# Scan products by row tiles of one head, and products of constants where TensorE waits

## The edit

`arn` becomes compact: for each direction and chunk two vectors of 64 tokens, without the zero halves and the head axis, three tiles of their own. The products that read it take 64 rows of one head each (rows 0 to 63, or 64 to 127) in place of 128 rows, and alternate between the heads. The Gram products go by direction and head in place of by `y` and direction; the evictions follow. The second LoRA products also take 64 rows each. GpSimd's clearing of `arn`, and the waits for it, go. Six places get products of constants (`idle_products`), whose results are not used.

```diff
-        pair_cols = area("pair_cols", [P, 6, P])
+        pair_cols = area("pair_cols", [P, 4, P])
...
-        arn = [tiles_of(f"arn{n}", NDIR, NCH, 2, 2, C)[:] for n in range(2)]
-        arn.append(x_tok[:].rearrange("p g (c y h s) -> p g c y h s", c=NCH, y=2, h=2))
+        arn = [tiles_of(f"arn{n}", NDIR, NCH, 2, C)[:] for n in range(3)]
...
-                    sp.wait_ge(states_out, KT - 2)
                     sp.dma_start(x_tok[:], x_rows).then_inc(rows_in, 16)
...
+            def idle_products(count, b):
+                for _ in range(count):
+                    mm(ps[:, b, 0:P], ones, ones, start=True, stop=True, skip_group_check=True)
...
             first_columns(BATCH - 1)
+            idle_products(24, 7)
...
-                mm(bank(b), pair_cols[:, 2 * f + n, :], lora[:, f, :], start=True, stop=True).then_inc(projected, 1)
+                mm(bank(b), pair_cols[head(n), f, :], lora[head(n), f, :], start=True, stop=True).then_inc(projected, 1)
...
-                for y_ in range(2):
-                    for n in range(NDIR):
-                        for c in range(NCH):
-                            last = mm(ps[:, 2 + 2 * y_ + n, wide(c)], both_vectors(q, n, c),
-                                      arn[q % 3][:, n, c, y_].rearrange("p h s -> p (h s)"), start=True, stop=True)
-                        last.then_inc(gram, 1)
+                for n in range(NDIR):
+                    for c in range(NCH):
+                        for h in range(2):
+                            last = mm(ps[:, 2 + 2 * n + h, wide(c)], both_vectors(q, n, c)[head(h)],
+                                      arn[q % 3][head(h), n, c].rearrange("p y s -> p (y s)"), start=True, stop=True)
+                    last.then_inc(gram, 1)
...
                 pe.wait_ge(start_in, q + 1)
+                pe.wait_ge(gram_in, 4 * q + 3)
...
             def from_state(p, j):
-                for n, h in lanes:
-                    c = chunk(n, j)
-                    last = mm(ps[solved_rows(c), h, x_col], arn[p % 3][:, n, c, 0, h, :], states[:, j, n, :],
-                              start=False, stop=True, skip_group_check=True)
+                for h in range(2):
+                    for n in range(NDIR):
+                        c = chunk(n, j)
+                        last = mm(ps[solved_rows(c), h, x_col], arn[p % 3][head(h), n, c, 0, :], states[head(h), j, n, :],
+                                  start=False, stop=True, skip_group_check=True)
...
             def next_state(p, j):
-                for h in range(2):
-                    for n in range(NDIR):
-                        c = chunk(n, j)
+                for n in range(NDIR):
+                    c = chunk(n, j)
+                    for h in range(2):
                         last = mm(ps[head(h), n, s_col], kb[:, n, c, head(h)], vu[:, n, c, h, :], start=False, stop=True,
...
             def outputs(p):
-                for h in range(2):
-                    for j in range(1, CPS):
-                        for n in range(NDIR):
-                            c = chunk(n, j)
-                            last = mm(ps[head(h), c % 2, cell(c)], states[:, j, n, :], arn[p % 3][:, n, c, 1, h, :],
+                for j in range(1, CPS):
+                    for n in range(NDIR):
+                        c = chunk(n, j)
+                        for h in range(2):
+                            last = mm(ps[head(h), c % 2, cell(c)], states[head(h), j, n, :], arn[p % 3][head(h), n, c, 1, :],
...
             lora_rates(0, (7, 1))
+            idle_products(38, 5)
...
-            for I in range(2):
-                turn(I)
+            pe.wait_ge(gated, KT)
+            idle_products(16, 6)
+            turn(0)
+            idle_products(20, 5)
+            turn(1)
...
-            for I in range(2, 4):
-                turn(I)
+            idle_products(12, 1)
+            turn(2)
+            idle_products(18, 5)
+            turn(3)
...
             gate_rows(3, 6)
+            idle_products(34, 3)
             turn_own(1, 0)
+            idle_products(14, 3)
...
-                if r < 3 and n == 0:
-                    dve.wait_ge(cleared, 3 + r)
...
-                for h, (lo, hi) in enumerate(halves):
-                    own(V.tensor_tensor(a[lo:hi, n, :, 0, h, :], chunks(t_kk[lo:hi]), chunks(s_exc[n][lo:hi]), ALU.mult))
-                    last = V.tensor_tensor(a[lo:hi, n, :, 1, h, :], chunks(r_all[lo:hi, r, :]), chunks(s_inc[n][lo:hi]), ALU.mult)
+                own(V.tensor_tensor(a[:, n, :, 0], chunks(t_kk), chunks(s_exc[n]), ALU.mult))
+                last = V.tensor_tensor(a[:, n, :, 1], chunks(r_all[:, r, :]), chunks(s_inc[n]), ALU.mult)
...
-                    dve.wait_ge(gram, 4 * q + 2 * y_ + n + 1)
+                    dve.wait_ge(gram, 2 * q + n + 1)
...
-            dve.wait_ge(cleared, 3)
...
-            G.memset(arn[0], 0.0).then_inc(cleared, 1)
...
-            for n in range(1, 3):
-                G.memset(arn[n], 0.0).then_inc(cleared, 1)
```

More of the change, by code:

```diff
@@ L689, in _ @@
             chunk = lambda n, j: j if n == 0 else CPS - 1 - j
-            lanes = [(n, h) for n in range(NDIR) for h in range(2)]
             head = lambda h: slice(h * C, (h + 1) * C)
@@ L707, in key_scales @@
                 for x in range(2):
-                    last = mm(ps[:, 6 + x, 0:HT], pair_cols[:, 4 + x, :], key_inv[:], start=True, stop=True)
+                    last = mm(ps[:, 6 + x, 0:HT], pair_cols[:, 2 + x, :], key_inv[:], start=True, stop=True)
                 last.then_inc(key_mm, 1)
             def second_lora(b, f, n):
-                mm(bank(b), pair_cols[:, 2 * f + n, :], lora[:, f, :], start=True, stop=True).then_inc(projected, 1)
+                mm(bank(b), pair_cols[head(n), f, :], lora[head(n), f, :], start=True, stop=True).then_inc(projected, 1)
             def lora_rates(r, banks=(6, 7)):
@@ L1276, in _ @@
             turn_group(GROUPS - 1)
-            pe.wait_ge(cleared, 6)
+            pe.wait_ge(cleared, 3)
             own_rows(P_DOWN1, FT, f_hi, f_lo, 0, lambda p: pe.wait_ge(ff_ready, FT + p // 2 + 1))
@@ L1836, in products @@
                         V.tensor_copy(pend[:, r % 3, 1, j:j + 1], by_step[:, CPS - 1 - j, 0:1])
-                for h, (lo, hi) in enumerate(halves):
-                    own(V.tensor_tensor(a[lo:hi, n, :, 0, h, :], chunks(t_kk[lo:hi]), chunks(s_exc[n][lo:hi]), ALU.mult))
-                    last = V.tensor_tensor(a[lo:hi, n, :, 1, h, :], chunks(r_all[lo:hi, r, :]), chunks(s_inc[n][lo:hi]), ALU.mult)
-                    if not h:
-                        own(last)
+                own(V.tensor_tensor(a[:, n, :, 0], chunks(t_kk), chunks(s_exc[n]), ALU.mult))
+                last = V.tensor_tensor(a[:, n, :, 1], chunks(r_all[:, r, :]), chunks(s_inc[n]), ALU.mult)
                 if n:
@@ L1872, in part @@
                 def part(y_, n):
-                    dve.wait_ge(gram, 4 * q + 2 * y_ + n + 1)
-                    msk = ct[:, K_GM + n * P + y_ * C:K_GM + n * P + (y_ + 1) * C].unsqueeze(1).broadcast_to([P, 2 * NCH, C])
-                    V.tensor_tensor(gx[q % 2][:, y_, n].rearrange("p c h s -> p (c h) s"),
-                                    ps[:, 2 + 2 * y_ + n, :].rearrange("p (e s) -> p e s", e=2 * NCH), msk, ALU.mult).then_inc(gram_in, 1)
+                    dve.wait_ge(gram, 2 * q + n + 1)
+                    msk = ct[:, K_GM + n * P + y_ * C:K_GM + n * P + (y_ + 1) * C].unsqueeze(1).unsqueeze(1).broadcast_to([P, 2, NCH, C])
+                    V.tensor_tensor(gx[q % 2][:, y_, n].rearrange("p c h s -> p h c s"),
+                                    ps[:, 2 + 2 * n:4 + 2 * n, :].rearrange("p h (c y s) -> p h c y s", c=NCH, y=2)[:, :, :, y_], msk,
+                                    ALU.mult).then_inc(gram_in, 1)
                 part(0, 0)
@@ L2237, in systems_across @@
                     pool.wait_ge(next_mm, LEVELS * q)
-                else:
-                    pool.wait_ge(cleared, 5)
                 for g in range(4):
@@ L2356 @@
     proj_w = arr(rw_rkv)[0][[1, 0, 2]].reshape(3 * KT, P, D)
-    pair_w = np.zeros((KT, P, 6, P), np.float32)
+    pair_w = np.zeros((KT, P, 4, P), np.float32)
     for f, w in enumerate((rw_wB, rw_aB)):
@@ L2361 @@
         for n in range(NDIR):
-            pair_w[:, n * C:(n + 1) * C, 2 * f + n] = w[n].transpose(1, 0, 2)
+            pair_w[:, n * C:(n + 1) * C, f] = w[n].transpose(1, 0, 2)
     sel_w = np.zeros((P, KT, C), np.float32)
@@ L2367 @@
             for half in range(2):
-                pair_w[m, half * C + 2 * m + h, 4 + half, h * HEAD:(h + 1) * HEAD] = 1.0
+                pair_w[m, half * C + 2 * m + h, 2 + half, h * HEAD:(h + 1) * HEAD] = 1.0
     gate_w = arr(rw_gB)[0].reshape(P, KT, P).transpose(1, 0, 2)
```

## The computation

```python
def step(S, inp):
    r_t, w_t, k_t, v_t, a_t, b_t = inp
    sa = jnp.einsum('bhij,bhj->bhi', S, a_t)
    S = S * w_t[:, :, None, :] + sa[..., None] * b_t[:, :, None, :] + v_t[..., None] * k_t[:, :, None, :]
    return S, jnp.einsum('bhij,bhj->bhi', S, r_t)
...
y = (_wkv_scan(r4, dec4[0], kd4[0], v4, -kk, kk * a4[0], reverse=False)
     + _wkv_scan(r4, dec4[1], kd4[1], v4, -kk, kk * a4[1], reverse=True))
...
x = x + g_m * _rmsnorm(out, ng[1])
h = _rmsnorm(x, ng[2]) * (1 + sc_m) + sh_m
f = _conv_ffn(h, P['ffn_up'][l], P['ffn_conv_w'][l], P['ffn_conv_b'][l], P['ffn_down'][l])
```

## The kernel as it stood

| | us |
|---|---|
| median of 3 runs | 925.5 |
| all runs | 959.49, 925.22, 925.5 |
| the profiled execution | 926.35 |
| its span, slowest core | 923.7 |
| PE busy | 773.6 (84%) |
| VectorE busy | 532.8 (58%) |
| ScalarE busy | 451.7 (49%) |
| GpSimd busy | 130.2 (14%) |

### One profiled run, no edit

How to read it: one execution, slowest core, us unless ns; L and a number is a source line. 1 busy time by engine, 2 the same in 40 slices (tenths; PEclk the granted TensorE clock), 3 DMA queues, 4 the chain that set the end, 5 groups by cost and what they waited for, 6 DMA issues and landing times.

```text
span 923.7 us, 22384 instructions; the slowest of 8 cores (910.7 to 924.3 us)
## 1 busy us (share of the span) xinstructions
PE 773.6 (84%) x9670; PEld 604.2 (65%) x9670; DVE 532.8 (58%) x1002; ACT 451.7 (49%) x826; POOL 130.2 (14%) x182
## 2 busy tenths in 40 slices
PE   3699985688898888978895999999996858488896
PEld 1399964376566665756674999999884735355453
DVE  0387846445364544644335777776444654579995
ACT  1455442433444434542435555555445645578874
POOL 0000014422414324131000000000001332000000
PEclk9899997889899979999898899999997988799998
DMA  8997441624526345353142455555664552479970
GB/s 263 331 322 225 138 136 53 214 98 153 201 98 204 106 149 187 111 190 131 60 140 69 139 183 184 181 184 183 202 188 150 176 170 71 146 242 292 316 229 12
DMA packets 37826, 157.72 MB, mean 171 GB/s; under 512 B 4448, under 2 KB 6304, under 8 KB 31200
## 3 DMA queue, kind: packets, MB, share of 16 engines
q1 hardware_dynamic: 37728, 156.29, 51.9%
HBM read 155.85 MB, written 0.26 MB: 169 GB/s over the span
## 4 chain that ended last, share of the span: by engine, by line
PE 40%; ACT 8%; DVE 7%; issue 2%; POOLq 0%; POOL 0%; ACTq 0%; DVEq 0%
PE ps L1104 6%; PE ps L1142 5%; PE ps L1143 5%; PE ps L1144 5%; PE ps L1204 4%; ACT split_w L1289 3%; PE ps L1271 3%; PE ps L962 2%; DVE split_w L1693 2%; PE ps L612 1%; PE ps L949 1%; PE ps L908 1%; ACT squares L1523 1%; PE ps L1235 1%; PE ps L1157 1%
## 5 line engine op out<-in xcount | busy, mean ns | idle before, releaser
L1693 DVE TENSOR_TENSOR split_w<-raw_w,split_w 128x1024 fp32r<-128x1024 f32 x143 | 175.3, 1239 | 59.3 <-ACT split_w L1289 58.6
L1289 ACT ACTIVATE split_w<-raw_w 128x1024 fp32r<-128x1024 f32 x149 | 155.5, 1052 | 53.0 <-PE ps L1104 30.8
L1142 PE MATMUL ps<-h_hi,split_w 128*128 128x256 f32 x352 | 99.9, 284 | 0.1
L1144 PE MATMUL ps<-h_hi,split_w 128*128 128x256 f32 x352 | 99.6, 283 | 0.0
L1143 PE MATMUL ps<-h_lo,split_w 128*128 128x256 f32 x352 | 99.6, 283 | 0.0
L1271 PE MATMUL ps<-split_w,ho_hi 128*66 128x512 f32 x176 | 58.1, 412 | 11.8 <-DVE split_w L1693 8.3
L1142 PEld LDWEIGHTS ps<-h_hi,split_w 128*128 128x128 f32 x352 | 67.6, 192 | 0.5 <-DVE h_lo L2056 0.5
L1143 PEld LDWEIGHTS ps<-h_lo,split_w 128*128 128x128 f32 x352 | 67.6, 192 | 0.0
L1144 PEld LDWEIGHTS ps<-h_hi,split_w 128*128 128x128 f32 x352 | 67.6, 192 | 0.0
L663 PE MATMUL ps<-x_split,split_w 128*128 128x256 f32 x192 | 56.0, 292 | 8.2 <-DVE x_split L1733 8.2
L1301 ACT ACTIVATE unit_row<-ps 128x256 f32<-128x256 f32 x48 | 18.3, 380 | 81.4 <-PE ps L612 74.2
(11 more groups left out here) (317 smaller groups left out, 1696.7 us busy)
## 6 DMA issues: line engine op xcount, KB each, us to landing
late_unit<-in_ada_w SPq DMA_DIRECT2D x40, 1024.0 KB, 5.9
raw_w<-in_up SPq DMA_DIRECT2D x68, 512.0 KB, 4.0
raw_w<-in_down SPq DMA_DIRECT2D x36, 512.0 KB, 4.2
raw_w<-in_proj_w SPq DMA_DIRECT2D x24, 512.0 KB, 11.9
first_unit<-in_ada_w SPq DMA_DIRECT2D x8, 1024.0 KB, 19.2
more_w<-in_up SPq DMA_DIRECT2D x9, 512.0 KB, 5.9
raw_w<-in_rw_o SPq DMA_DIRECT2D x8, 512.0 KB, 4.2
pair_cols<-in_pair_w SPq DMA_DIRECT2D x8, 384.0 KB, 7.3
```

Of the source, the lines that this page charges most:

```text
L1142: mm(bank(up_bank(t, x)), wh[:, o:o + P], h_hi[:, k], start=(k == 0), stop=False)
L1144: last = mm(bank(up_bank(t, x)), wl[:, o:o + P], h_hi[:, k], start=False, stop=(k == KT - 1))
L1289: A(split_w[:, piece_part[n], 0], raw_slots[raw_slot[n]], ACT.Copy).then_inc(w_hi, 1)
L1693: V.tensor_tensor(split_w[:, piece_part[n], 1], raw_slots[raw_slot[n]], split_w[:, piece_part[n], 0].bitcast(F32), ALU.subtract).then_inc( ...
```

## Forecast, written ahead of the run

Bounds: the scan's chain of TensorE products alternating with VectorE and ScalarE, and the low clock after TensorE's waits at joints. About 13 us outside the steady scan plus 8 us in it made 21 us; predicted 905 us, between 886 and 919.

## Measured

Faster: a run takes 1.4% less time than it did.

The changed kernel takes 913.56 us (911.36 to 915.29, 4 runs) against 925.62 us of the kernel before: a ratio of 0.9859, with an interval of 0.9825 to 0.9894, so 12 us less. Run again beside one of the experiments it took 912.62 us against 927.75, a ratio of 0.9819 (0.9783 to 0.9855).

The account below looks back on a forecast made before the run.

Parts of the forecast that it names:

- a gain of over 2%: Whole kernel: faster by over 2%, chance 0.58, against 0.37 for within 2% and 0.05 for slower.
- The halves of the rows overlap: In the scan, tiles on different row halves run at the same time, shortening Gram, state outputs and LoRA products.
- The strongest way to the other side: Halves do not overlap: VectorE's second mask waits 1.93 us more in eight stages; constants overrun their waits; about 938 us.
- The scan brings 8 us over eight stages: Scan products fall by up to 3 us a stage, a third to a half reaching the chain: 8 us.
- the 1 us that was let through: Each scan stage: of up to 3 us saved, a third to a half was let reach the chain.
- The clock at the projections and three joints brings 8 us: Constant products hold the clock up: 2 us after the first projections' wait, some 2 us at each of three joints.
- 2.5 us at the first Gram and 3 us from the memset and VectorE: Scan's start: 2.5 us from the slow Gram; 3 us from the 1.80 us memset and four short VectorE products.

## Afterwards

### Why the prediction was right in its range and too hopeful in its middle

The forecast was 905 us, from 21 us of gain; the kernel took 913.6 us, 12 us less than the 925.6 us of the kernel before. The direction and the range held; a gain of over 2%, to which the forecast gave the largest chance, did not come (1.4%). None of the sums below brought more than was counted; they fell short by 1.8, 2.8 and 2.1 us, and attention and the first MLP gave back another 1.8.

- **The main cause of the outcome.** Outside the steady scan the change gains about what it should. In the five steady scan stages it gains nothing, as its shorter products open idle holes at the head of each stage, and the granted clock then falls: in the median of the cores those stages took 189.2 us before and 191.5 us after, with the clock over that stretch at 0.934 before and 0.864 after. With both holes filled by constant products, six stages with 1.9 us more work each, the kernel took 905.7 us against 912.6 us of the changed kernel on the same chip, and the five stages 182.2 us against 193.0.
- **The halves of the rows overlap: right.** The Gram's 32 instructions went from 3.84 to 2.06 us at full clock. The strongest way to the other side, 938 us, had the halves not overlapping, and fell with that. The Trainium skill, TensorEngine Tiling (Array Packing), section Key Properties, says that different tiles can load weights and multiply in parallel. The trace agrees, with a factor of 1.86 here.
- **The scan brings 8 us over eight stages: the step that failed.** It counted each stage's shorter products at the clock of before. At an equal clock a stage is indeed 1.2 to 1.9 us shorter, by a fit over the stages of both kernels, at least the 1 us that was let through. But the Gram's shorter time reaches nothing at the stage's head: VectorE's second mask now waits for all 32 instructions, 2.06 us, where it waited for the first half, 1.93 us, so that its systems are ready 4.76 us behind the Gram's start as against 4.75 before, and the norm's variance comes at 7.12 as against 7.10 us. TensorE was through early and then waited, on core 0, 1.07 us for VectorE and 0.90 us for ScalarE, and the clock stood at 0.50 in the 8 us behind (0.64 to 0.77 in the mean of cores and stages, where it had been 1.00). By the fit the lower clock gave back 1.7 to 1.9 us a stage. The first two stages gained 2.3 us; the last two, in the last of which products of the output projection lie between the scan's, gained 5.9 us; the five between lost 2.3. That is 5.9 us in all where 8 were counted, and from other stages than thought.
- **The clock at the projections and three joints brings 8 us: right in kind, a little large.** The clock rose to 0.97 to 1.00 at all of them. The medians of the cores gained 2.5 us at the projections, 1.2 us at the joint ahead of the first MLP, some 0.6 us at the joint ahead of attention (by the end of its transposes), and 1.9 us from the joint ahead of the second MLP to the end, 6.2 us together; attention between them gave back 1.4 us. The constants alone, all eight calls of the diff, brought 4.8 us on the slowest core.
- **2.5 us at the first Gram and 3 us from the memset and VectorE: half of it.** The Gram fell from 6.36 to 2.06 us (with the tiles alone it took 3.79 us and with the constants alone 3.84, medians of the cores, so each did its part), but the step behind it came only 1.5 us sooner, since VectorE had its masks and systems to do; the clearing and the shorter VectorE work brought the first Gram 1.2 us nearer. 2.7 us where 5.5 were counted.
- **The new wait of the first factors (the first step of the triangular solve) for VectorE's third eviction.** The forecast did not price it. TensorE idles 1.07 us there in each steady stage, some 0.7 of them by this wait, but it is not the wait itself that cost: with four constant products in it, the step behind (the variance of the norm) came at the same 222.53 us on core 0, and the stages were still 1.8 us shorter than in the changed kernel (182.7 against 191.5 us over five). Issuing the Gram products of the key direction first takes that wait away, but the Gram then took 3.79 us again, and the kernel took 0.9891 of the kernel before, no better than the changed kernel's 0.9859.
- **What stays open.** Whether the tiles and the constants bring more together than the sum of the two alone (0.5% each against 1.4%): the intervals of the slowest core do not decide it, the mean of the cores' spans says more (17.1 us against 7.1 and 4.6), and why is not shown. Whether the fall goes by the hole itself or by the amount of work in the head. And how much of the low clock farther back in each stage (0.76 at 26 to 28 us behind the Gram in the changed kernel, 0.78 before, 0.89 with the first hole filled) could be filled likewise: this was not tried.

That waits between bursts of products can bring the array's clock down again each time is what the Trainium skill, TensorE: Matmul & The Clock Gate, section "HAM oscillation — how this bites in real kernels", describes for a kernel that waits on transfers. This trace agrees, with 1.00 ahead of the two holes and 0.50 behind them on core 0, for waits of about 1 us on VectorE and ScalarE in place of transfers.

### What to carry to other kernels

Where TensorE's clock is near a fall, a product made shorter is not a gain until what follows it can start sooner: look at the granted clock in the windows behind the place, before and after, and not only at the durations. If the shorter work opens a wait, put products of constants into it, sized by the wait in the timeline, and compare the instructions behind at the same start. Place them in front of a signal that nobody needs yet: here four products in a wait of 1.07 us delayed nothing and gave 8.8 us over five stages in the trace. In the kernel's time less was left, 2 us on the slowest core (within the scatter) and some 3.6 us in the mean of the cores, so measure the whole kernel too. And ask which instruction of a shortened group the next engine waits for: if it waited for the first half and now waits for the whole, half the length brings it nothing.

### What the runs showed of the hardware that was not expected

- A wait of 1.07 us and one of 0.90 us, 0.7 us of work apart, are followed by a fall of the clock from 1.00 to 0.50 for 8 us; the second alone, with the first filled, is not (core 0, third Gram). Over 8 cores and five stages the clock 8 to 10 us behind the Gram's start was 0.64 with both waits and 1.00 with the second alone.
- The outputs from the values use all 128 rows and 64 columns of the array in both kernels. Only their order changed, with the two column halves now in turn rather than one half after the other: their 32 instructions went from 1.90 to 1.15 us at full clock.
- A group of LoRA products, 4 instructions of 256 columns, took 1.10 us at full clock on 128 rows; on 64 rows in turn they take 0.70 us at full clock, and 1.22 us at half clock. At half clock the tiles had lost all that they had won.
